# Constants multiplied in the first two long waits of each attention stage

## The edit

A new function, `fill`, multiplies the identity with 256 columns of the cosine table into the bank that was just taken. It is called with a count of 12 in the steps "group" and "values" of G = 1, behind the `take` of the bank and ahead of the wait for the data. The products that follow begin anew in the same bank and write over it.

```diff
+            def fill(b, count):
+
+                for _ in range(count):
+                    mm(pst[:, b, 0:256], ident, cosT[:, 0:256], True, True)
+
             def sample_cmp(l, part, G):
                 if part == "scores":
...
                 elif part == "group":
                     b = take((l, G, "gsum"), "quad")
+                    if G:
+                        fill(b, 12)
                     pe.wait_ge(sem("pn_ready"), after("pn_ready", (l, G)))
                     i = mm(pst[:, b, 0:127], cst[:, K_GSUM:K_GSUM + P], cmp_p, True, True)
                     i.then_inc(sem("group_summed"), up("group_summed", (l, G)))
...
                     i = nc.tensor.transpose(pst[0:127, b, 0:P], cmp_p, ident)
                     i.then_inc(sem("turned"), up("turned", (l, G, "cs")))
                     b = take((l, G, "Ocs"), "quad")
+                    if G:
+                        fill(b, 12)
                     pe.wait_ge(sem("copied_v"), after("copied_v", (l, G, "cs")))
```

## What the kernel has to compute

```python
s = jnp.einsum('bthgd,bchd->bthgc', q_c, kc) * scale
p_cmp = _masked_softmax(s, mc)
o_cmp = jnp.einsum('bthgc,bchd->bthgd', p_cmp.astype(vc.dtype), vc)
score = _cmp_to_slc(p_cmp.sum(axis=3), n_slc)
...
_, idx = lax.top_k(score, k_sel)
```

## The kernel as it stood

| what | value |
|---|---|
| median of three runs | 2139.49 us (2138.99 to 2143.24) |
| the profiled execution's own time | 2140.62 us |
| its span | 2138.8 us |
| TensorE busy | 2041.5 us, 95% |
| VectorE busy | 954.6 us, 45% |
| ScalarE busy | 461.2 us, 22% |
| GpSimd busy | 504.9 us, 24% |
| mean granted TensorE clock | 0.973 |
| share of TensorE in the chain that ended last | 86% |

### Profiler output for the unedited kernel

The page is one execution under the profiler, slowest core; times in us unless marked ns, Lnnn a source line. Parts: engine busy times, 40 slices in busy tenths (PEclk is TensorE's granted clock), DMA queues, the critical chain, the costliest instruction groups (busy, mean ns, idle before and its releaser), DMA issues.

```text
span 2138.8 us, 30665 instructions
## 1 busy us (share of the span) xinstructions
PE 2041.5 (95%) x11930; PEld 1657.8 (78%) x11930; DVE 954.6 (45%) x1945; ACT 461.2 (22%) x1034; POOL 504.9 (24%) x646
## 2 busy tenths in 40 slices
PE   7999997888999999999999999888899999999997
PEld 6789885556888888888887988755588888888885
DVE  4464336672453154154346623377615521522524
ACT  3340013332211011012225211133322111100111
POOL 2000213433212032033300022154411321311312
PEclk9999997999999999999999999989999999999998
DMA  9404432440322232233621062514312322222211
GB/s 278 102 1 149 158 129 92 165 144 7 91 79 79 72 86 79 69 89 99 167 77 32 11 217 92 195 52 187 89 40 62 97 75 79 83 70 79 87 31 48
DMA packets 246639, 205.24 MB, mean 96 GB/s; under 512 B 26808, under 2 KB 232352, under 8 KB 244064
## 3 DMA queue, kind: packets, MB, share of 16 engines
q1 hardware_dynamic: 231680, 126.13, 20.6%
q0 software_dynamic: 14816, 77.15, 9.9%
HBM read 197.09 MB, written 14.48 MB: 99 GB/s over the span
## 4 chain that ended last, share of the span: by engine, by line
PE 86%; DVE 8%; ACT 2%; issue 2%; SPq 1%; POOL 0%; DMA 0%; DVEq 0%; ACTq 0%
PE ps L388 47%; PE ps L880 24%; PE ps L508 6%; PE ps L509 6%; PE ps L569 2%; PE ps L557 1%; DVE ov L1840 1%; DVE ps L2013 1%; DVE ar L2067 1%; PE ps L597 0%; ACT ov L1500 0%; DVE ov L1852 0%; DVE ts L1692 0%; SPq L994 0%; ACT hT L1500 0%
## 5 line engine op out<-in xcount | busy, mean ns | idle before, releaser
L388 PE MATMUL ps<-ov,wr 128*128 128x272 f32 x1024 | 240.8, 393 | 0.0
L880 PE MATMUL ps<-ar,w 128*128 128x272 f32 x960 | 226.5, 393 | 0.0
L388 PEld LDWEIGHTS ps<-ov,wr 128*128 128x128 f32 x1024 | 194.1, 190 | 39.3
L388 PE MATMUL ps<-hT,wr 128*128 128x272 f32 x896 | 212.7, 395 | 0.6 <-ACT ov L1432 0.6
L880 PEld LDWEIGHTS ps<-ar,w 128*128 128x128 f32 x960 | 182.6, 190 | 37.4
L388 PEld LDWEIGHTS ps<-hT,wr 128*128 128x128 f32 x896 | 171.2, 191 | 36.8 <-issue 1.4
L388 PE MATMUL ps<-ov,ar 128*128 128x272 f32 x768 | 180.1, 393 | 2.0 <-DVE hT L2055 2.0
L388 PEld LDWEIGHTS ps<-ov,ar 128*128 128x128 f32 x768 | 145.7, 190 | 32.0 <-issue 2.4
L508 PE MATMUL ps<-ar,w 128*128 128x256 f32 (+1 forms) x576 | 166.1, 370 | 0.0
L509 PE MATMUL ps<-ar,w 128*128 128x256 f32 (+1 forms) x576 | 164.7, 368 | 0.0
L388 PE MATMUL ps<-hT,ar 128*128 128x272 f32 x640 | 151.5, 393 | 0.8 <-ACT ov L1432 0.6
(11 more groups left out here) (359 smaller groups left out, 3064.9 us busy)
## 6 DMA issues: line engine op xcount, KB each, us to landing
wr<-in_ffn_w_in SPq DMA_DIRECT2D x53, 512.0 KB, 3.7
ar<-in_ffn_w_in SPq DMA_DIRECT2D x43, 512.0 KB, 3.7
wr<-in_ffn_w_down SPq DMA_DIRECT2D x27, 512.0 KB, 4.0
ar<-in_ffn_w_down SPq DMA_DIRECT2D x21, 512.0 KB, 4.1
ar<-in_cache_win_kv POOLq DMA_DIRECT2D x4, 2048.0 KB, 8.2
out_s_win<-in_cache_win_kv SPq DMA_DIRECT2D x16, 508.0 KB, 8.0
wr<-in_w_in SPq DMA_DIRECT2D x14, 512.0 KB, 3.5
ar<-in_w_in SPq DMA_DIRECT2D x12, 512.0 KB, 3.5
```

The costliest lines, as they stand in the source:

```text
L388: mm = lambda o, a, b, st, sp: nc.tensor.matmul(o, a, b, start=st, stop=sp)
L880: j = nc.tensor.matmul(pst[:, b + i, 0:TH], w[:, k, :], rhs(k), start=first and k == 0, stop=k == 3, skip_group_check=True)
```

## Expected

TensorE was taken to bound the kernel over its whole span, though it waits where the change acts. Per layer 7.5 + 0.4 - 3.0 = 4.9 us, for two layers 9.8 us: 2149 us, range 2143.5 to 2158 us.

## Measured

The kernel now needs 0.91% more time.

| | before | after |
|---|---|---|
| median | 2139.24 us (2138.72 to 2143.24, 4 runs) | 2160.44 us (2151.84 to 2163.46, 4 runs) |
| ratio | | 1.0091, 95% interval 1.0077 to 1.0105 |
| the profiled execution's own time, its span | 2140.62, 2138.8 us | 2151.84, 2150.0 us |
| mean granted TensorE clock | 0.973 | 0.978 |

The change made the kernel 21 us slower, although the mean granted clock rose. The profiled execution after the change is the shortest of the four, 11.2 us over the one before; a second trace of the same kernel, at 2162.90 us, comes with the experiments.

What follows compares the result with a forecast made beforehand.

Steps and rivals of the forecast that it cites:

- That the first filling stands on the path and costs 7.5 us a layer: First wait of each attention stage: the bank ends it, so the filling runs whole behind it, delaying the group product, 7.5 us.
- That the second filling overhangs its wait by 0.4 us: Second wait of each attention stage: the bank is already free, so the filling stands in the wait; 0.4 us added per layer.
- That 3.0 us a layer come back: Attention stage of each layer: 3.0 us taken off the sum, supposing the clock returns while the filling runs.
- That nothing behind this stretch changes: From the first pair's products on, the rest of the program was put at no change.

## Afterwards

### Why the prediction was right in its direction and wrong in its size

The main cause of the slower kernel is the place of the first filling. It is issued behind the claim of a PSUM bank, and that claim, not the data, is what ends the first wait of the attention stage: in the trace before, the weights were ready at 337.52 us and the bank at 338.24 us. So none of the filling can run in the wait of 6.3 us; all twelve products run behind it, while VectorE and ScalarE stand idle for the most part, and hold back the group product by 7.29 us in the first layer and 7.43 us in the second. With the same filling issued ahead of the claim, into an idle bank, the kernel took 2141.6 us in place of 2160.6 us. With the first filling alone, as the change places it, it took 2153.1 us, with the second alone 2144.0 us, against 2140.4 us before.

*That the first filling stands on the path and costs 7.5 us a layer.* It stands there. No run shows the 7.5 us of the sum. It was the author's estimate and supposed, as the next two terms do, that the clock comes back while the filling runs, which no trace before the change had shown. In its place the first trace after the change shows 7.29 and 7.43 us, a second one 6.73 and 7.91 us. The size depends on when the clock returns within the filling: 4.1 and 4.4 us after its start in the first trace, 3.0 and 5.3 us in the second. In the first layer of the first trace the granted clock is 0.50 from 338 to 342 us, as the filling begins, and 1.00 from 344 us on.

*That the second filling overhangs its wait by 0.4 us.* No run shows the 0.4 us of the sum; the first trace shows 0.9 us in the first layer in its place. The clock is 1.00 there and the wait is as long as before, but the twelve products take 5.27 us and the copy that they cover ends 4.28 us after they begin.

*That 3.0 us a layer come back.* No run shows the 3.0 us of the sum, an estimate too; in its place 3.5 us came back. The stretch from the last scores ahead of the first wait to the first pair's products grew from 32.26 to 36.94 us and from 32.25 to 37.08 us, that is by 4.7 and 4.8 us, against a forecast of 4.9 us. This is 7.36 us for the filling and 0.9 us of overhang less the 3.5 us; that the sum came out so close is in part luck, as the overhang and what came back were each put 0.5 us too small and cancel. TensorE's own work did become much shorter (the group product took 0.38 us in place of 0.80 us), but VectorE set the pace, and it turned into a longer wait for VectorE: after the change it waits 2.95 us for a copy where it had waited 0.72 us.

*That nothing behind this stretch changes.* This step failed. The sum of 9.8 us ended at the first pair's products, and the rest of the program was put at no change without a reason, from the one trace before. The measured loss was 21.2 us, and the time lay outside the range. The terms that were left out, by the traces: the rest of the attention stage takes 143.2 to 145.8 us or 148.6 to 151.2 us, according to where the clock falls. In eight of the nine shorter ones it fell some 65 us behind the first pair's products, for 3.4 us, on work that ends in a wait for VectorE; the slowed work took up that wait (0.15 to 0.20 us of it is left, against 1.72 us elsewhere). In all seven longer ones it fell some 74 us behind them, for 6.8 us, on work with no such wait behind it, and in one of them, compared product by product with the kernel before, 3.1 us were lost there. And in the trace of an execution of 2162.9 us the second layer's compression, the stage ahead of its attention, took 9.2 us more, at half clock for 17 us, after a gathered block had come late. That execution splits into 9.9 us for the two stretches, 9.2 us for the compression and 3.6 us for the two rests, less 0.3 us at the start. The longer rest is there without the change as well: the first layer took 149.0 us for its rest in a kernel whose fillings stand in the second layer alone. Of nine runs of the changed kernel, three took 2150.6 to 2154.5 us, near the forecast, and six 2160.2 to 2163.8 us; single runs of the kernel before reach 2147.2 us.

*What a full clock is worth here.* With the filling issued ahead of the claim, where it costs nothing, the clock is 1.00 through both waits, and the stretch is 2.5 and 2.1 us shorter. With the 1.0 us that the second filling overhangs in this kernel (346.75 to 347.75 us in the first layer), the full clock is worth some 3 us there, less than half of what the filling costs behind the claim. The time is still that of before (ratio 1.000, 0.999 to 1.001). In the one execution of it that was traced, the longest of ten, both rests are of the longer kind, which takes the gain back; whether they are in the others isn't known.

What stays open: only one of the six long executions was traced, so whether the compression or the rests lengthened the other five isn't known. Their mean granted clock is 0.975 to 0.978, against 0.974 for the traced one and 0.978 to 0.980 for the three short ones: time at half clock goes with the longer times in the main, but where it lies isn't on record. Nor is it known why the change, and the second layer's fillings alone (2153.55 us, some 13 us over the kernel before, of which the stretch takes 5.1 us), lose more than the stretches show.

### What to carry to other kernels

Before work is put into a wait, look up which of the conditions ends it last, and issue the work ahead of that one: a filling behind the claim of a buffer runs after the wait, not in it, and here the difference was 19 us. A filler needs a buffer that is already free, and a length that fits the wait at the clock it will meet: here twelve float32 products of 256 columns took 5.3 us at full clock, 0.9 us too long for the second wait, and 6.7 to 7.9 us where they began at half clock (0.50). Where another engine sets the pace, a full clock on TensorE shows as a longer wait for it, and half clock can cost nothing where such a wait follows; a gain of a few microseconds has to be judged over the whole program, since here falls of the clock elsewhere moved it by as much.

### What the runs showed of the hardware that was not expected

The clock stayed at half for some 17 us while TensorE was busy without a break. In the windows from 1355 to 1370 us of the second trace above, TensorE is busy for 5.00 of each 5.00 us and the clock is 0.50; it was doing products of 62 columns until 1368 us and of 256 columns from then on, and was back at full within 1370 to 1375 us (0.83). In the first trace after the change the same products of 62 columns ran at a clock of 1.00. TensorE's timeline there:

```profile
1367.66 0.63 PE L509 MATMUL ps<-ar,w 128*128 128x62 f32 x2
1368.09 1.17 PE L508 MATMUL ps<-ar,w 128*128 128x256 f32 x2
...
1372.54 0.59 PE L508 MATMUL ps<-ar,w 128*128 128x256 f32 x2
```

Ahead of the fall stood a wait of 1.57 us, far less than the 6.3 us of the attention stage; the seven traces with 0.48 or 0.49 us there have no fall, but that the wait set it off isn't shown beyond that. And a higher mean clock was no sign of a faster kernel: 0.978 after the change against 0.973 before, with 11.2 us more.
